# A decoder step on eight cores: four more row tiles transposed by DMA, and earlier loads of rows and weights

### What does this kernel compute?

```python
h = rmsnorm(x, g_mix)                       # 17 row tiles of 128 tokens
u, v, p, q, gate_logits = split(h @ w_in)   # 512, 512, 256, 256, 3072 columns
u = gelu(u); vhat = layernorm(gelu(v), g_v, b_v)
a = (u * (tril(w_s) @ vhat + b_s)) @ w_out_a          # per chunk of 128 positions
b = (pool_scale * grouped(mean_window(p) - p)) @ w_out_b
k, v_ = split(rmsnorm(mem, g_mem) @ w_kv)             # 256 memory rows
c = softmax(q @ k.T / 8) @ v_ @ w_out_c
x = x + (sig(g_a) * a + sig(g_b) * b + sig(g_c) * c) @ w_o
x = x + relu(rmsnorm(x, g_ffn) @ w_up) ** 2 @ w_down
y = rmsnorm(x, g_final)
```

### Which lines change?

Row tiles 8 to 11 are transposed by DMA transfers instead of TensorE. Rows 4 and 5 get a place of their own (the later buffer of the memory rows), so that they are loaded without waiting; rows 6 and 7 wait for the norms of 0 and 1, and the p/q and u weights are issued ahead of most roots. In the first block ScalarE squares rows ahead of copying, and VectorE takes over the copies of tiles 2, 4 and 6 (ScalarE that of 3). Around 95 to 115 us the order of scores, U products, norms of tiles 14 and 15 and pool weights is moved. The tables `bnd` and `cst` share a semaphore, as do the sample's mix table and the pool weights. On SyncE's queue the transposes of 8 and of 9 to 11 stand before and after the loads of the memory rows.

```diff
--- before.py
+++ after.py
@@ -190,9 +190,9 @@
             return [16] if j == 4 else [4 * j + i for i in range(4)]
 
 
-        HT_BY = {t: "hT_act" for t in (0, 2, 4, 6, 8, 9, 10, 11, 16)}
-        HT_BY.update({t: "hT_dve" for t in (1, 3, 5, 7, 12)})
-        HT_BY.update({t: "hT_dma%d" % (t % 4) for t in (13, 14, 15)})
+        HT_BY = {t: "hT_act" for t in (0, 3, 16)}
+        HT_BY.update({t: "hT_dve" for t in (1, 2, 4, 5, 6, 7, 12)})
+        HT_BY.update({t: "hT_dma%d" % (t % 4) for t in (8, 9, 10, 11, 13, 14, 15)})
 
 
         CH = {"v": 0, "pq": 1, "u": 2, "kv": 3}
@@ -228,9 +228,13 @@
                 [(m, si) for m in range(3, 8) for si in range(5)]
         GATE_NO = {ms: 3 * i for i, ms in enumerate(MERGE)}
 
+        def xst_of(t):
+
+            return memx[:, (t - 4) * 1024:(t - 3) * 1024] if t in (4, 5) else xst[t - 6 if t in (6, 7) else t % 4]
+
         def x_by(t):
 
-            return "%s%d" % ("x_pool" if 2 <= t < 8 else "x_in", t % 4)
+            return "x_pool%d" % t if 2 <= t < 8 else "x_in%d" % (t % 4)
 
         def q_by(j):
 
@@ -368,7 +372,7 @@
                 c0, c1 = hcols(j)
                 pe.wait_ge(*at("plo", btiles(j)[-1]))
                 if j == 0:
-                    pe.wait_ge(*at("d_bnd"))
+                    pe.wait_ge(*at("d_tab", 1))
                 if j == 4:
                     pe.wait_ge(*at("sth"))
                     pe.wait_ge(*at("d_bnds"))
@@ -631,20 +635,16 @@
             MIX(0, 0)
             U(0, 2)
             MIX(0, 1)
-            T(8)
             U(0, 3)
             MIX(0, 2)
             U(1, 0)
             MIX(0, 3)
-            T(9)
             U(1, 1)
             MIX(1, 0)
             U(1, 2)
             MIX(1, 1)
-            T(10)
             U(1, 3)
             MIX(1, 2)
-            T(11)
             MIX(1, 3)
 
             P(8)
@@ -662,21 +662,21 @@
             T(12)
             S(0, 0)
             WIN(2)
+            U(2, 0)
             S(0, 1)
-            U(2, 0)
+            U(2, 1)
             AV(0, 0)
             AV(0, 1)
-            U(2, 1)
+            U(2, 2)
             MIX(2, 0)
-            U(2, 2)
+            U(2, 3)
             MIX(2, 1)
-            U(2, 3)
             MIX(2, 2)
             MIX(2, 3)
 
             P(12)
+            S(1, 0)
             P(13)
-            S(1, 0)
             P(14)
             S(1, 1)
             P(15)
@@ -785,8 +785,8 @@
 
                 act.wait_ge(*at(x_by(t), t))
                 if t >= 4:
-                    act.wait_ge(*at("mm_tr", t - 4))
-                up(fn(xnA[t % 4], xst[t % 4], AF.Square, accum_out=s_sq(t)), "sumsq", t)
+                    act.wait_ge(*at(HT_BY[t - 4] if 12 <= t < 16 else "mm_tr", t - 4))
+                up(fn(xnA[t % 4], xst_of(t), AF.Square, accum_out=s_sq(t)), "sumsq", t)
 
             def square_mem(i):
                 if i == 0:
@@ -915,18 +915,16 @@
             square(1)
             T(0)
             square(2)
-            T(2)
             square(3)
             square(4)
             V(0)
             V(1)
             square(5)
-            T(4)
+            T(3)
+            square(6)
             V(2)
-            square(6)
+            square(7)
             V(3)
-            square(7)
-            T(6)
             V(4)
             V(5)
             V(6)
@@ -944,15 +942,9 @@
             U(0, 0)
             U(0, 1)
             U(0, 2)
-            T(8)
             U(0, 3)
-            U(1, 0)
-            T(9)
-            U(1, 1)
-            U(1, 2)
-            T(10)
-            U(1, 3)
-            T(11)
+            for g in range(4):
+                U(1, g)
             P(8)
             square_mem(0)
             square_mem(1)
@@ -973,14 +965,16 @@
             V_cast(1)
             V(11)
             S(0, 0)
+            U(2, 0)
             S(0, 1)
+            U(2, 1)
             AV(0, 0)
             AV(0, 1)
-            for g in range(4):
-                U(2, g)
+            U(2, 2)
+            U(2, 3)
             P(12)
+            S(1, 0)
             P(13)
-            S(1, 0)
             P(14)
             S(1, 1)
             square(16)
@@ -1084,7 +1078,7 @@
                 if t == 0:
                     dve.wait_ge(*at("gb_row", 1))
                 dve.wait_ge(*at("rstd", NORMS[t][0]))
-                up(stt(xnA[t % 4], xst[t % 4], s_rs(t), gb[:], ALU.mult, ALU.mult), "xn", t)
+                up(stt(xnA[t % 4], xst_of(t), s_rs(t), gb[:], ALU.mult, ALU.mult), "xn", t)
 
             def NM(i):
                 if i == 0:
@@ -1145,9 +1139,9 @@
                     up(copy(pm[:, ft, c0:c1], place[("win", j, ft)][:, 0:c1 - c0]), "pm", j, ft)
 
             def mask(i):
-                dve.wait_ge(*at("d_wst%d" % i))
+                dve.wait_ge(*at("d_wst%d" % i, *(["wpf"] if i else [])))
                 if i == 0:
-                    dve.wait_ge(*at("d_cst"))
+                    dve.wait_ge(*at("d_tab", 1))
                 up(tt(wsf[i], wsf[i], maskT.unsqueeze(1).broadcast_to([128, 4, 128]), ALU.mult), "wsm", i)
 
             def spatial_bias():
@@ -1185,7 +1179,7 @@
                     up(copy(fW[t][:, 0:256], place[("vm", t)][:, 0:256]), "vf", t)
 
             def pool_weights():
-                dve.wait_ge(*at("d_wpf"))
+                dve.wait_ge(*at("d_wst1", "wpf"))
                 for ft in range(2):
                     ins = ts(wpbd[:, ft, :], wpf[:, ft * 128:(ft + 1) * 128], pscol[:, ft:ft + 1], None, ALU.mult)
                 up(ins, "wpbd")
@@ -1291,31 +1285,33 @@
             T(1)
             mean(2)
             N(2)
+            T(2)
             mean(3)
             N(3)
             mean(4)
-            T(3)
             N(4)
             mean(5)
             N(5)
+            T(4)
+            mean(6)
+            N(6)
             T(5)
-            mean(6)
+            mean(7)
+            N(7)
+            T(6)
             V(0)
-            N(6)
-            mean(7)
             V(1)
-            N(7)
+            T(7)
             V(2)
-            T(7)
             V(3)
-            V(4)
-            V(5)
             VF(0, 4)
             for t in range(4):
                 P(t)
             for t in range(4):
                 VO(t)
             mask(0)
+            V(4)
+            V(5)
             V(6)
             WIN(0)
             for t in range(4, 8):
@@ -1361,13 +1357,13 @@
             WIN(2)
             for t in range(8, 12):
                 VO(t)
+            N(14)
             AV(0, 0)
             AV(0, 1)
-            pool_weights()
-            N(14)
+            N(15)
             MIX(2, 0)
             MIX(2, 1)
-            N(15)
+            pool_weights()
             MIX(2, 2)
             MIX(2, 3)
             P(12)
@@ -1495,9 +1491,9 @@
                 dma(pool.dma_start(out=slots[slot_of[nm]][:, a * 2048:(a + 1) * 2048], in_=wpk[CH[nm]][:, a * 2048:(a + 1) * 2048]), *w_mark(nm, a))
 
             def load_row(t):
-                if t >= 4:
-                    pool.wait_ge(*at("xn", t - 4))
-                dma(pool.dma_start(out=xst[t % 4], in_=xrow(t)), x_by(t), t)
+                if t in (6, 7):
+                    pool.wait_ge(*at("xn", t - 6))
+                dma(pool.dma_start(out=xst_of(t), in_=xrow(t)), x_by(t), t)
 
             def rstd(t, n=1):
                 if t == 0:
@@ -1576,23 +1572,22 @@
             load_half("v", 0)
             load_row(2)
             load_half("v", 1)
-            load_row(3)
+            for t in (3, 4, 5):
+                load_row(t)
             rstd(0)
-            load_row(4)
+            load_row(6)
             rstd(1)
-            load_row(5)
+            load_row(7)
+            load_half("pq", 0)
             rstd(2)
-            load_row(6)
+            load_half("pq", 1)
             rstd(3)
             rstd(4)
-            load_row(7)
-            load_half("pq", 0)
+            load_half("u", 0)
             rstd(5)
-            load_half("pq", 1)
+            load_half("u", 1)
             rstd(6)
-            load_half("u", 0)
             rstd(7)
-            load_half("u", 1)
             VF(0, 4)
             mask(0)
             rstd(8, 2)
@@ -1668,7 +1663,7 @@
         def sync_program(sp):
             def load_row(t):
                 if t >= 4:
-                    sp.wait_ge(*at("xn", t - 4))
+                    sp.wait_ge(*at("xn", t - 2 if t in (8, 9) else t - 4))
                 dma(sp.dma_start(out=xst[t % 4], in_=xrow(t)), x_by(t), t)
 
             def load_wst(i):
@@ -1684,19 +1679,22 @@
             for t in range(2):
                 load_row(t)
             sp.wait_ge(*at(*w_mark("pq", 0)))
-            dma(sp.dma_start(out=bnd[:, B_CUR:B_SC], in_=cb[:, B_CUR:B_SC]), "d_bnd")
-            dma(sp.dma_start(out=cstt[:], in_=cst), "d_cst")
+            dma(sp.dma_start(out=bnd[:, B_CUR:B_SC], in_=cb[:, B_CUR:B_SC]), "d_tab", 0)
+            dma(sp.dma_start(out=cstt[:], in_=cst), "d_tab", 1)
             load_wst(0)
```

(5 more changed lines are left out.)

### What does the profiler show before the change?

How to read it: one execution, slowest core, us unless ns; L and a number is a source line. 1 busy time by engine, 2 the same in 40 slices (tenths; PEclk the granted TensorE clock), 3 DMA queues, 4 the chain that set the end, 5 groups by cost and what they waited for, 6 DMA issues and landing times.

```text
span 927.8 us, 15075 instructions; the slowest of 8 cores (925.3 to 927.8 us)
## 1 busy us (share of the span) xinstructions
PE 906.2 (98%) x5164; PEld 462.9 (50%) x5164; DVE 383.7 (41%) x639; ACT 305.2 (33%) x541; POOL 263.2 (28%) x287
## 2 busy tenths in 40 slices
PE   6999999999999999999999999999999999999996
PEld 2566454445555555544455444554445544455443
DVE  3667673242322232349532443214432234311576
ACT  4456847864222222223333001330013300133333
POOL 2224316233443443324333001330013310133112
PEclk9999999999999999999999999999999999999999
DMA  8884778022762221096720504005031050310133
GB/s 205 156 213 138 135 132 161 1 45 49 199 120 46 46 47 27 20 263 118 126 51 1 91 1 76 15 1 91 1 65 27 1 90 2 56 36 1 69 159 158
DMA packets 37942, 75.15 MB, mean 81 GB/s; under 512 B 23134, under 2 KB 24157, under 8 KB 34414
## 3 DMA queue, kind: packets, MB, share of 16 engines
q0 software_dynamic: 6768, 38.80, 24.0%
q1 hardware_dynamic: 30812, 35.10, 13.3%
q10 hardware_dynamic: 290, 0.30, 0.1%
HBM read 94.49 MB, written 10.22 MB: 113 GB/s over the span
## 4 chain that ended last, share of the span: by engine, by line
PE 94%; DVE 2%; ACT 1%; DMA 1%; issue 1%; POOL 0%; POOLq 0%; DVEq 0%; ACTq 0%; SPq 0%
PE bank L288 93%; DVE X L1069 1%; PE bank L307 1%; DMA X<-x 1%; ACT X L782 1%; DMA hT<-X 1%; ACT L782 0%; POOL stats L1486 0%; ACT fE L782 0%; DVE stats L1101 0%; DVE stats L1066 0%; POOLq L79 0%; DVE fA L1069 0%; DVE hT L1072 0%; DVE X L1061 0%
## 5 line engine op out<-in xcount | busy, mean ns | idle before, releaser
L288 PE MATMUL bank<-hT,slot 128*128 128x436 bf16 (+3 forms) x2480 | 466.5, 347 | 1.7 <-ACT X L782 1.0
L288 PEld LDWEIGHTS bank<-hT,slot 128*128 128x128 bf16 x2480 | 239.2, 98 | 213.9 <-issue 4.3
L288 PE MATMUL bank<-slot,CR 128*128 128x512 bf16 (+1 forms) x1384 | 296.3, 377 | 0.0
L288 PEld LDWEIGHTS bank<-slot,CR 128*128 128x128 bf16 x1384 | 135.4, 98 | 159.8
L782 ACT ACTIVATE fA<-bank 128x436 f32<-128x436 f32 (+2 forms) x207 | 110.3, 542 | 318.4 <-PE bank L288 293.4
L1069 DVE SCALAR_TENSOR_TENSOR X<-bank,stats,X 128x512 f32<-128x512 f32 (+1 forms) x137 | 102.3, 747 | 118.5 <-PE bank L288 118.5
L782 ACT ACTIVATE fW<-bank 128x436 f32<-128x436 f32 (+2 forms) x103 | 54.7, 533 | 167.1 <-PE bank L288 159.6
L1486 POOL TENSOR_TENSOR CR<-fA 128x436 bf16<-128x436 f32 (+1 forms) x69 | 67.5, 980 | 106.2 <-ACT fA L782 103.5
L1061 DVE TENSOR_TENSOR CR<-fA 128x436 bf16<-128x436 f32 (+1 forms) x51 | 32.8, 646 | 114.8 <-ACT fA L782 114.8
L1061 DVE TENSOR_TENSOR fA<-bank,fA 128x436 f32<-128x436 f32 (+1 forms) x77 | 42.8, 604 | 83.0 <-PE bank L288 82.9
L782 ACT ACTIVATE CC<-X 128x1024 bf16<-128x1024 f32 (+2 forms) x36 | 36.3, 1009 | 81.3 <-DVE X L1061 42.0
(11 more groups left out here) (111 smaller groups left out, 475.8 us busy)
## 6 DMA issues: line engine op xcount, KB each, us to landing
slot<-wpk POOLq DMA_DIRECT2D x27, 1024.0 KB, 12.8
X<-x SPq DMA_DIRECT2D x28, 512.0 KB, 10.6
y<-hT SPq DMA_DIRECT2D x16, 512.0 KB, 2.6
slot<-wpk POOLq DMA_DIRECT2D x6, 512.0 KB, 9.8
X<-x POOLq DMA_DIRECT2D x6, 512.0 KB, 9.5
CR<-ck POOLq DMA_DIRECT2D x4, 512.0 KB, 10.5
CR<-cv POOLq DMA_DIRECT2D x4, 512.0 KB, 13.0
CR<-mem SPq DMA_DIRECT2D x2, 512.0 KB, 8.3
```

What stands on the lines that cost most here:

```text
L288: return pe.matmul(out, lhsT=lhsT, rhs=rhs, start=first, stop=last)
```

### What were the times without the change?

| what | before |
|---|---|
| time, median of 3 | 931.37 us |
| profiled execution: its time, span of the slowest core | 929.5 us, 927.8 us |
| TensorE (PE) busy | 906.2 us, 98% |
| VectorE, ScalarE, GpSimd busy | 383.7, 305.2, 263.2 us |
| PE busy in 0 to 20 and 20 to 40 us | 13.71, 15.42 us |
| granted TensorE clock in 0 to 20, 20 to 40, 40 to 60 us | 1.00, 0.91, 1.00 |
| DMA share in the same stretches | 0.91, 0.79, 0.79 |
| PE busy in 100 to 120 us | 18.32 us |

### What did the forecast say?

TensorE, busy for 98% of the span, was taken to set the time. Gains 2.2 + 1.8 - 1.5 + 1.3 = 3.8 us, about 3 after loss to the denser DMA queue, gave 928.4 us, 8 in 10 between 925 and 932.5.

### Did it help?

Change in run time: +0.76%.

The changed kernel is slower: 938.16 us, the median of 4 runs, against 930.99 us of the kernel before on the same chip; the ratio is 1.0076, with a 95% interval of 1.0059 to 1.0094.

A forecast was written before the change was run, and what follows sets the result against it.

The forecast's parts named there:

- The start wins 2.2 us: At the kernel's start, TensorE's waits before transposes of tiles 3, 6 and 7, 4.6 us together, shrink: 2.2 us won.
- Four transposes leave TensorE: Row tiles 8 to 11: TensorE sheds four transposes of about 0.45 us each, 1.8 us won.
- They bring 1.5 us of new wait: Products of tiles 8 to 11 wait for DMA transposes; tile 11 lands near 78 us, due about 75.7: 1.5 us lost.
- the queueing behind the memory rows: Slower case: transposes queue behind memory rows and late tables, tile 11 comes 6 us late, start gains under 1: about 934 us.
- the 0.18 of all slower outcomes: Chance given to the whole kernel ending slower, against 0.58 faster by over 0.2% and 0.24 within.
- Near 113 us the new order ends waits of 1.6 us: Waits of 1.35 us for tile 15's transpose and 0.25 us just before should go: 1.3 us won.
- The clock was counted only as something to win: TensorE can gain where its granted clock is lower; after the start's longest wait 8 matmuls took 3.11 us, later ones 1.89.

### Why the change made the kernel slower, and where the prediction failed

The prediction was 928.4 us, and the changed kernel takes 938.16. Two causes stand behind the difference, each shown by taking it away. The DMA transposes of tiles 8 to 11 come late, because three loads of 512 KB stand ahead of most of them in the same queue: with the transposes back on TensorE the kernel took 932.95 us, and with only the loads issued first 934.85. And the new order of scores and U products makes ScalarE load seven tables between 92 and 124 us where it loaded four: with the old order on TensorE and ScalarE it took 935.06 us. With the transposes on TensorE and the old order on all engines it took 927.73 us, 0.42% faster than before: what remains there of the change is its start, the earlier loads and squares.

- *The start wins 2.2 us, by earlier rows and squares ahead of copies.* Right. In the profile it wins 1.86 us by 59 us, and alone it makes the whole kernel faster by 0.27 to 0.56% (2.5 to 5.2 us).
- *Four transposes leave TensorE, 1.8 us.* Right: the p products of tile 8 start 3.64 us earlier, of which 1.8 are these.
- *They bring 1.5 us of new wait, so that this part is about even.* This step failed. It took 4.9 us from issue to landing, a median of three transposes that ran before the change at another place (they ranged from 3.0 to 8.0), and looked only at tile 11, the last; its own two times, 78 and 75.7 us, lie 2.3 us apart. In the changed kernel, on its slowest core, the transpose of tile 9 lands 11.8 us after its issue, behind the memory gain and rows; TensorE waits 4.14 us for it, runs the next 24 products in 4.33 us and not in 2.75 because its granted clock fell to 0.63 in that stretch, and later waits 0.98 us more for ScalarE, which stands waiting for rows issued 5 us late by the same queue. The sum, 6.7 us, is over four times the forecast. With the memory loads issued first, the wait fell to 1.49 us on that kernel's slowest core and to 0.7 to 2.2 on others, near the forecast. The prediction did name the queueing behind the memory rows as a way to lose, at about 934 us, with tile 11 6 us late and a start of under 1 us. The mechanism was this one, but neither of these came: tile 9 was the late one and the start won 1.86 us. The diff, in which the loads stand between the transposes, spoke for more weight on it than the 0.18 of all slower outcomes.
- *Near 113 us the new order ends waits of 1.6 us, worth 1.3.* This step failed too, and by an omission: it asked what the new order does to TensorE and VectorE, not to ScalarE. Turns between exponentials and GELUs cost a table load of 1.28 us each; two loads and a GELU, 3.16 us, stand between the two halves of the exponentials, which ran in one piece before. TensorE waits 2.30 us for the second attention product, the next 8 matmuls take 3.35 us for 1.90, and VectorE's third mix comes so late, behind the pool weights, that a p product waits another 1.69 us. From 97 to 128 us the profile loses 4.8 us. With the transposes on TensorE and VectorE's old order, so that only the new order on TensorE and ScalarE was left, the kernel took 934.95 us, 7.2 more than with the old order everywhere (0.91% by the ratios, 8.5 us); VectorE's new order makes good 2 to 3.5 us of it. And the wait for the transpose of tile 15, 1.35 us before, is gone on all cores with the changed start alone, so the new order was not needed for it; why it goes there is open. That the loss goes with the new order is shown by putting it back; that it is the table loads in it is read from ScalarE's timeline.
- *The clock was counted only as something to win.* Both long waits show the other side: behind them come a stretch at a granted clock of 0.63 and one at 0.65, which cost 1.6 and 1.45 us, together 3 us and part of the sums above.

On the table load, the Trainium skill (ScalarE: Activation LUTs, What ACT_TABLE_LOAD costs) gives about 1283 ns for the load and about 1380 ns more for a drain at each switch. The trace has the first figure, 1.28 us; it shows no drain, as a GELU ends at 103.15 us, the load starts at 103.17 and the next exponential at 104.46, 1.29 us after the load's start.

On the queue, the Trainium skill (DMA: Bandwidth & Descriptors, Issuing engines are not separate DMA queues) says that transfers of all issuing engines run on the same 16 DMA engines and interleave. From 64 to 68 us the trace agrees, with 55 packets of GpSimd's queue and 1125 of SyncE's; from 60 to 64 us it shows 74 of GpSimd's and none of SyncE's, which had transfers issued. The wait for tile 9 came from the order within one queue: from 68 to 72 us all 202 packets were SyncE's, 22 of them small, and moving three loads ahead closed that gap.

Open is the exact share of the late rows: with the memory loads first and ScalarE's copy moved ahead of their squares, the wait before the memory product is gone on all cores and another stands in its place on five, and the time of 933.59 us is within the uncertainty of the 934.85 us without the move. Open too is what GpSimd's queue adds, which alone moved packets from 60 to 64 us.

### What carries over to other kernels?

Price a DMA transpose by what stands ahead of it in its queue, not by the median of others elsewhere: here a transpose of the same size landed 3.0 us after its issue at best and 11.8 us after it behind 1.5 MB of loads. Read the queue's order in the program, and look at the first consumer as well as the last. Before you interleave products of two kinds to fill TensorE, look at the engine that evacuates them; if their functions need different tables, each turn costs that engine a load (1.28 us here). A wait of some microseconds on TensorE can cost more than its length: those of 4.14 and 2.30 us on the slowest core were followed by a lower clock that cost 1.6 and 1.45 us more, though on another core the products behind a wait of 1.91 us ran at full speed.

### What was not expected of the hardware?

- Issuing a DMA transpose took SyncE 1.23 us at best, but up to 6.82 us (that of tile 10, at 68.05 us) while the loads ahead were under way, and nothing behind it in the queue was issued meanwhile. With those loads issued earlier, the longest took 4.40 us. What sets it was not tried.
- VectorE's two small products for the pool weights took 0.47 us before (at 103.29 us, with GpSimd idle) and 2.15 us in the changed kernel (at 115.49 us, while GpSimd ran two tensor products, 2.49 us together). With the four row tiles back on TensorE they took 2.15 us again, beside the same two products. That the two engines slow each other is likely but was not tried by itself. These products stood in front of a mix that TensorE waited for.
